# First six weight panels fetched in halves over two queues, and used in two rounds over halves of x

## The chip, the cores and the metric

The kernel runs on 8 cores of one Trainium2 chip. Every core runs the same program on its own slice of the tokens and reads all weights from HBM. The time is the device time of the slowest core in microseconds (us). The engines are TensorE (PE), VectorE (DVE), ScalarE (ACT), GpSimd (POOL) and SyncE (SP). SP and ACT can each start DMA transfers from their own queue.

## The reference, cut to what matters

One decoder layer: a norm, one wide projection into four branches and four gates, the branches' own work, their merge, cross attention and an MLP. The change touches only the beginning:

```python
h = rmsnorm(x, P['norm_mix_g'][l])
z = h @ w_in
a_u, b_h, b_b, b_c, c_uv, d_in, g_in = jnp.split(z, SPLIT_POINTS, axis=-1)
d_a, d_b = jnp.split(d_in, 2, axis=-1)
cc_ext = jnp.concatenate([cconv_prev, d_a * jax.nn.sigmoid(d_b)], axis=1)
d_c = causal_dwconv(cc_ext, cconv_w) + cconv_b
```

`rmsnorm` multiplies by `rsqrt(mean(x*x) + eps)` per token and by a gain per feature. All data is float32.

## The kernel before

**Layout.** Features lie on the 128 partitions, in 8 tiles (`KT`), tokens along the rows: `x` is 128 x 8 x 166. The weights are cut into panels of 8 x 128 x 128 (512 KB) in order of use; two neighbours are a pair (1 MB), one row of 8 KB in each partition. Each pair has a home: six in the tile `ring`, others in `extra`. PE multiplies the 8 tiles of a panel with the 8 tiles of x into one PSUM bank (one unit); six banks take turns, so unit 6 needs the bank of unit 0 read out.

**Beginning.** The first eight units are da0, db0, da1, db1, da2, db2, da3, db3, the two halves of the gated unit of branch D. They use `gx`, x times the gain without the division by the root mean square, which is applied when the banks are read. This lets PE begin before the sum of squares is known. SP sends x in two halves (tiles 0 to 3 and 4 to 7) and the first four panels in halves over the same tiles (`first`, line 396), in this order: x's first half (line 399); half panel 0; half panel 1; half panels 2 and 3 in one transfer; x's second half (line 403); for the other tiles, half panels 0 and 1 in one transfer, 2 and 3 in one; then whole pairs from the third on (`pair`, line 387). ACT's queue sends only the gains (line 748).

**PE.** After ten warm-up products (line 462) PE runs two rounds over the four panels (line 484), each over half of the tiles; every product with panel 0 waits for its tile of `gx`. Then comes the column sum over partitions of the squares (`column_sums`, line 462), whole units da2 to db3 (`unit`, line 457), and, with the normed `h`, the branch units a, bh, bc, bb, cv, cu, g.

**The others.** ACT loads a table with a dummy (line 750), squares each half of x (line 755) and takes the root (line 761). DVE makes the eight tiles of `gx` (line 927), adds the squares of eight tiles in one reduce (line 919), takes the reciprocal (line 931), scales `h` in two pieces (line 935) and then, for each c, reads da and db out of their banks times the reciprocal (lines 941 and 944), waits for ACT's sigmoid (line 771) and writes the gated product (lines 948 and 950).

All waits are written by hand with semaphores; each engine runs its list in order.

Of the kernel before, what the change touches and what calls it, by code (L numbers as in the profile page):

```python
# [64 lines left out]
V_EARLY = 2  # L65
KEY_SLOTS = 3
WARM_UP = 10
Y_TILES = (0, 3, 6, 8)
PANELS = [(n, c) for c in range(CT) for n in ("da", "db")]
PANELS += [("a", g) for g in range(CT)]  # L70
# [87 lines left out]
def build_program():  # L158
# [6 lines left out]
        return nc.dram_tensor(name, shape, F32, kind="ExternalOutput").ap()  # L165

    x_d = dram_in("x", [2, P, KT // 2, TX])
    first_d = dram_in("first", [2, 4, P, KT // 2 * P])
    mem_d = dram_in("mem", [P, KT, N_MEM])
    weights_d = dram_in("weights", [N_PAIRS - 2, P, 2 * KT * P])  # L170
    cols_d, mats_d = dram_in("cols", [P, N_COLS]), dram_in("mats", [P, N_MATS])
    kc_d, vc_d = dram_in("k_cache", [P, KT, N_MEM]), dram_in("v_cache", [P, MT, D_MODEL])
    y_d = dram_out("y", [P, KT, T])
# [9 lines left out]
        return ctx.enter_context(nc.semaphore(name))  # L183

    ring = sb("ring", [P, RING, 2 * KT * P])
    x, h, squares = sb("x_in", [P, KT, TX]), sb("h", [P, KT, TX]), sb("squares", [P, KT, TX])
# [84 lines left out]
    sgu_b = mat("sgu_b", CT * T).rearrange("p (g c) -> p g c", g=CT)  # L271
    inv_count = mat("inv_count", CT * LEN_A).rearrange("p (g c) -> p g c", g=CT)

    first_in = [sem(f"first_in{j}") for j in range(3)]
    home_in = [sem(f"home_in{i}") for i in range(HOMES)]
    x_in, x_in2, mem_got, cols_in, mats_in, mats_in2 = sem("x_in_sem"), sem("x_in2"), sem("mem_got"), sem("cols_in"), sem("mats_in"), sem("mats_in2")
    gains_in = sem("gains_in")
# [52 lines left out]
    def raw(panel):  # L330

        at = PANEL_OF[panel]
        return home(at // 2)[:, (at % 2) * KT * P:(at % 2 + 1) * KT * P]

    def has_come(panel):
        i = PANEL_OF[panel] // 2
        return home_in[HOME_OF[i]], 16 * TURN_OF[i]

    def memory_weights(j):

# [20 lines left out]
    with ctx, nc.Block() as block:  # L361

        @block.sync
        def _(sp):
            def home_is_free(i):

                if BEFORE[i] is not None:
                    for j in range(2):
                        sp.wait_ge(*has_left(2 * BEFORE[i] + j))
                if i < F1_PAIR or BEFORE[i] is not None and BEFORE[i] >= F1_PAIR:  # L370
                    return
                if HOME_OF[i] == HOME_KEYS:
# [12 lines left out]
            def pair(i):  # L385
                home_is_free(i)
                sp.dma_start(home(i), weights_d[i - 2]).then_inc(home_in[HOME_OF[i]], 16)

            half = KT // 2

            def first(s, panels, done):

                for at in range(panels[0] // 2, panels[-1] // 2 + 1):
                    inside = [n % 2 for n in panels if n // 2 == at]
                    dst = home(at).rearrange("p (b s c) -> p b s c", b=2, s=2)[:, inside[0]:inside[-1] + 1, s, :]
                    sp.dma_start(dst, first_d[s, 2 * at + inside[0]:2 * at + inside[-1] + 1].rearrange(  # L396
                        "b p c -> p b c")).then_inc(done, 16)

            sp.dma_start(x[:, 0:half, :], x_d[0]).then_inc(x_in, 16)
            first(0, [0], first_in[0])  # L400
            first(0, [1], first_in[1])
            first(0, [2, 3], first_in[2])
            sp.dma_start(x[:, half:, :], x_d[1]).then_inc(x_in2, 16)
            first(1, [0, 1], home_in[0])
            first(1, [2, 3], home_in[1])
            for i in range(2, N_PAIRS):
                pair(i)
                if i == 4:
                    sp.dma_start(cols[:, KT:], cols_d[:, KT:]).then_inc(cols_in, 16)
# [24 lines left out]

        @block.tensor
        def _(pe):
# [35 lines left out]


            for s in range(2):
                for j, (n, c) in enumerate(PANELS[0:4]):
                    if s == 0:
                        pe.wait_ge(first_in[min(j, 2)], 16)
                        w = raw((n, c)).rearrange("p (k c) -> p k c", k=KT)
                    else:
                        w = panel(n, c)  # L480
                    for k in range(s * KT // 2, (s + 1) * KT // 2):
                        if j == 0:
                            pe.wait_ge(gx_ready, k + 1)
                        ins = mm(bank((n, c))[:, 0:TX], w[:, k, :], gx[:, k, :], start=k == 0, stop=k == KT - 1)  # L484
                    if s == 1:
                        ins.then_inc(unit_done, 1)
            pe.wait_ge(x_part, 1)
            column_sums(AUX0[:, 0:TX], part_sum[:, 0:TX]).then_inc(x_sum, 1)
            for c in range(2, CT):
                unit("da", c, lambda k: gx[:, k, :], TX)  # L490
                unit("db", c, lambda k: gx[:, k, :], TX)
            pe.wait_ge(h_ready, 2)
# [252 lines left out]
        def _(act):  # L745
            f = nc.scalar.activation

            act.dma_start(cols[:, 0:KT], cols_d[:, 0:KT]).then_inc(gains_in, 16)
            act.wait_ge(consts_set, 1)
            f(soft[:, 0, 0:1], eps[:, :], ACT.Square)  # L750

            half = KT // 2
            for j in range(2):
                act.wait_ge(x_in2 if j else x_in, 16)
                f(squares[:, j * half:(j + 1) * half, :], x[:, j * half:(j + 1) * half, :],
                  ACT.Square).then_inc(x_sq, 1)

            def root(dst, src, n, summed, done):
# [150 lines left out]
        def _(dve):  # L909
# [13 lines left out]

            half = KT // 2
            for k in range(KT):
                dve.wait_ge(x_in2 if k >= half else x_in, 16)
                v.tensor_scalar(gx[:, k, :], x[:, k, :], col("norm_mix_g", k), None, ALU.mult).then_inc(gx_ready, 1)
            dve.wait_ge(x_sq, 2)
            feature_sum(part_sum[:, 0:TX], squares[:, :, :], x_part)
            dve.wait_ge(x_std, 1)  # L930
            link(v.reciprocal(rstd[:, :], rstd[:, :]))
            dve.wait_ge(gx_ready, KT)
            for j in range(2):
                part = slice(j * half, (j + 1) * half)
                v.tensor_tensor(h[:, part, :], gx[:, part, :], over_tiles(rstd[:, :], half),
                                ALU.mult).then_inc(h_ready, 1)

            for c in range(CT):
# [4 lines left out]
                dve.wait_ge(*is_done(("db", c)))  # L943
                v.tensor_tensor(sig[:, c % 2, :], bank(("db", c))[:, 0:TX], rstd[:, :],
                                ALU.mult).then_inc(out_sem(("db", c)), 1)
                dve.wait_ge(sig_ready, c + 1)
# [3 lines left out]
                v.tensor_tensor(d_ext[:, c, EXT_D - DEC_L:], glu[:, c % 2, HALO + TOK:], sig[:, c % 2, HALO + TOK:],  # L950
                                ALU.mult).then_inc(d_in_ready, 1)
            def memory_square_sum():
                dve.wait_ge(mem_sqd, 1)
                feature_sum(mrstd[:, :], mem_sq, mem_part)
# [444 lines left out]
```

## Time and profile before

| what | value |
|---|---|
| median of 3 runs | 395.22 us (395.18 to 420.84) |
| profiled execution, its own time | 394.98 us |
| its span, slowest core (core 7) | 393.4 us |
| spans of the 8 cores | 392.3 to 393.4 us |
| PE busy | 383.7 us (98%) |
| DVE, ACT, POOL busy | 152.2, 89.9, 64.9 us |
| read from HBM | 101.70 MB |

The span is the time from the first to the last instruction on one core; the time holds 1.6 us more around it. In the rows below, PE, DVE, ACT and POOL are busy rows of the engines, ACTq and SPq are the instructions with which ACT and SP start a transfer. Transfers are not rows of their own: their issue has a start, and the landing is given as the time from that start to the semaphore.

### The profile page before, as it was taken

The page shows a single profiled execution, that of the slowest core. Times are in us where ns is not written, and L with a number is a line of the kernel's source. Part 1 is how long each engine was busy: PE and PEld are TensorE (multiplying, and loading weights), DVE is VectorE, ACT ScalarE, POOL GpSimd, SP SyncE. Part 2 cuts the span into 40 slices and gives each one's busy share as a digit, 9 for nine tenths or more (in the row PEclk, how much of TensorE's full clock was granted, in tenths as well). Part 3 has the DMA queues.
Part 4 walks back from the last instruction along what each step waited for, and adds up shares of the span by engine and source line. Part 5 has one row for each costly group of instructions (what it writes and reads, how often), then busy time and mean ns, then how long its engine had stood idle before and what let it go on. Part 6 is the DMA issues. An engine that isn't in the chain of part 4 may idle for free.

```text
span 393.4 us, 8569 instructions; the slowest of 8 cores (392.3 to 393.4 us)
## 1 busy us (share of the span) xinstructions
PE 383.7 (98%) x3101; PEld 374.3 (95%) x3101; DVE 152.2 (39%) x361; ACT 89.9 (23%) x209; POOL 64.9 (16%) x136
## 2 busy tenths in 40 slices
PE   7999999999999999999999999999999999999993
PEld 7899999999999988999999978999999999999992
DVE  1452988619926376334423265133111110000102
ACT  2121103343344472003111461211111112000000
POOL 0004884012000000133320000022222220000000
PEclk9999999999999999999999999999999999999998
DMA  7999999999997399588896899068999999860001
GB/s 192 327 335 334 341 333 343 320 343 346 339 336 285 96 298 318 219 267 302 273 321 218 297 289 333 21 220 274 317 332 345 341 348 330 303 202 2 1 2 57
DMA packets 16808, 103.28 MB, mean 262 GB/s; under 512 B 1888, under 2 KB 3296, under 8 KB 4864
## 3 DMA queue, kind: packets, MB, share of 16 engines
q1 hardware_dynamic: 16224, 102.53, 78.4%
q8 instruction: 26, 0.43, 0.4%
q10 hardware_dynamic: 544, 0.21, 0.2%
q14 instruction: 14, 0.11, 0.1%
HBM read 101.70 MB, written 1.03 MB: 261 GB/s over the span
## 4 chain that ended last, share of the span: by engine, by line
PE 95%; DMA 2%; SPq 1%; DVE 0%; issue 0%; ACT 0%; DVEq 0%; ACTq 0%
PE ps L457 54%; PE ps L739 15%; PE ps L612 8%; PE ps L588 4%; PE ps L572 4%; DMA ring<-first 2%; PE ps L573 2%; PE ps L589 2%; PE ps L484 1%; PE ps L624 1%; PE ps L704 1%; PE ps L654 1%; PE ps L462 1%; SPq L396 0%; PE ps L688 0%
## 5 line engine op out<-in xcount | busy, mean ns | idle before, releaser
L457 PE MATMUL ps<-h,ring 128*128 128x136 f32 (+2 forms) x640 | 76.8, 280 | 0.0
L457 PEld LDWEIGHTS ps<-h,ring 128*128 128x128 f32 x640 | 75.8, 189 | 0.1
L457 PE MATMUL ps<-h,extra 128*128 128x136 f32 (+1 forms) x384 | 45.6, 278 | 0.0
L457 PEld LDWEIGHTS ps<-h,extra 128*128 128x128 f32 x384 | 45.1, 189 | 0.0
L989 DVE SCALAR_TENSOR_TENSOR conv<-d_ext,cols_s,conv 128x166 f32<-128x166 f32 x120 | 42.9, 430 | 0.0
L739 PE MATMUL ps<-big,ring 128*128 128x136 f32 x320 | 37.6, 279 | 0.0
L739 PEld LDWEIGHTS ps<-big,ring 128*128 128x128 f32 x320 | 37.3, 190 | 0.0
L457 PE MATMUL ps<-x_in,extra 128*128 128x136 f32 x256 | 30.1, 278 | 0.0
L457 PE MATMUL ps<-x_in,ring 128*128 128x136 f32 x256 | 30.0, 278 | 0.0
L457 PEld LDWEIGHTS ps<-x_in,extra 128*128 128x128 f32 x256 | 29.9, 189 | 0.0
L612 PE MATMUL ps<-branch,ring 128*128 128x136 f32 x256 | 29.8, 279 | 0.0
L457 PEld LDWEIGHTS ps<-x_in,ring 128*128 128x128 f32 x256 | 29.8, 189 | 0.0
L612 PEld LDWEIGHTS ps<-branch,ring 128*128 128x128 f32 x256 | 29.7, 190 | 0.1
L1273 POOL TENSOR_TENSOR squares<-squares 128x136 f32<-128x136 f32 x20 | 8.9, 445 | 120.6 <-ACT squares L857 120.6
L1177 DVE TENSOR_TENSOR big<-big 128x136 f32<-128x136 f32 x32 | 9.7, 304 | 47.0 <-ACT big L767 46.8
L457 PE MATMUL ps<-merged,ring 128*128 128x136 f32 x224 | 26.3, 279 | 0.0
L457 PEld LDWEIGHTS ps<-merged,ring 128*128 128x128 f32 x224 | 26.1, 190 | 0.0
L1282 POOL TENSOR_TENSOR big<-big,mrstd 128x136 f32<-128x136 f32 x32 | 15.1, 471 | 44.5 <-DVE big L1177 44.5
L739 PE MATMUL ps<-big,extra 128*128 128x136 f32 x192 | 22.4, 279 | 0.0
L739 PEld LDWEIGHTS ps<-big,extra 128*128 128x128 f32 x192 | 22.3, 190 | 0.0
L767 ACT ACTIVATE big<-ps 128x136 f32<-128x136 f32 x32 | 9.1, 284 | 50.0 <-PE ps L457 50.0
L1108 DVE TENSOR_TENSOR x_in<-ps,x 128x136 f32<-128x136 f32 x7 | 2.1, 300 | 47.0 <-PE ps L739 47.0
(195 smaller groups left out, 448.2 us busy)
## 6 DMA issues: line engine op xcount, KB each, us to landing
ring<-weights SPq DMA_DIRECT2D x64, 1024.0 KB, 12.2
extra<-weights SPq DMA_DIRECT2D x26, 1024.0 KB, 17.6
ring<-first SPq DMA_DIRECT2D x3, 512.0 KB, 9.6
big<-mem SPq DMA_DIRECT2D x1, 1024.0 KB, 23.6
k_cache_s<-k_cache SPq DMA_DIRECT2D x1, 1024.0 KB, 10.2
v_cache_s<-v_cache SPq DMA_DIRECT2D x1, 1024.0 KB, 12.6
x_in<-x SPq DMA_DIRECT2D x2, 332.0 KB, 5.6
mats_s<-mats SPq DMA_DIRECT2D x1, 608.0 KB, 24.4
```

Of the source, the lines that this page charges most:

```text
L457: ins = mm(bank((n, i))[:, 0:width], w[:, k, :], rhs(k), start=k == 0, stop=k == KT - 1)
L572: mm(both, hi[:, k, :], mem_pair[:, :, k, :], start=k == 0, stop=False)
L573: ins = mm(out[:, 0:N_MEM], lo[:, k, :], mem_hi[:, k, :], start=False, stop=k == KT - 1)
L588: mm(both, mem_hi[:, k, rows], w[:, :, :, k, :], start=k == 0, stop=False)
L589: ins = mm(both[:, 0], mem_lo[:, k, rows], w[:, 0, :, k, :], start=False, stop=k == KT - 1)
L612: ins = mm(bank(("p", 2 * i + s))[:, 0:T], w[:, CT * s + c, :], branch[:, CT * b + c, :], start=c == 0, stop=c == CT - 1)
L739: ins = mm(bank(("f2", m))[:, 0:T], w[:, k, :], hidden[:, n, :], start=n == 0 and m < KT - 1, stop=n == FT - 1)
L767: f(dst, bank(unit)[:, 0:width], func, **kw).then_inc(out_sem(unit), 1)
L989: ins = v.scalar_tensor_tensor(out=out, in0=seen, scalar=col("cconv_w", i * CT + c), in1=out, op0=ALU.mult, op1=ALU.add)
L1177: v.tensor_tensor(tile, tile, tile, ALU.mult).then_inc(hidden_ready, 1)
L1273: link(g_.tensor_tensor(squares[:, 0, 0:T], squares[:, 0, 0:T], squares[:, m, 0:T], ALU.add))
L1282: g_.tensor_tensor(hidden[:, n, :], hidden[:, n, :], inv_ms, ALU.mult).then_inc(hid_scaled, 1)
```

## The change

The first six panels, da0 to db2, are brought in halves, each half panel (256 KB) a transfer with a semaphore of its own. Half panels 0, 2 and 4 of each round go by ACT's queue behind the gains, 1, 3 and 5 by SP's queue, as x does. Both rounds run over six panels; the column sum stands ahead of panel 3 in the second round. DVE adds the squares of x's first half into one more tile of `squares` ahead of `gx`'s tile 4, and the later reduce takes five tiles in place of eight. DVE reads da0, db0, da1 and db1 out of their banks before it scales `h`, and the gated products follow one step behind the readings. Of ACT's list, the six transfers stand ahead of the table load.

```diff
+FIRST = 6
-    first_d = dram_in("first", [2, 4, P, KT // 2 * P])
+    first_d = dram_in("first", [2, FIRST, P, KT // 2 * P])
-    x, h, squares = ..., sb("squares", [P, KT, TX])
+    x, h, squares = ..., sb("squares", [P, KT + 1, TX])
-    first_in = [sem(f"first_in{j}") for j in range(3)]
+    first_in = [[sem(f"first_in{s}_{j}") for j in range(FIRST)] for s in range(2)]
...
             sp.dma_start(x[:, 0:half, :], x_d[0]).then_inc(x_in, 16)
-            first(0, [0], first_in[0])
-            first(0, [1], first_in[1])
-            first(0, [2, 3], first_in[2])
+            for j in range(1, FIRST, 2):
+                first(0, j)
             sp.dma_start(x[:, half:, :], x_d[1]).then_inc(x_in2, 16)
-            first(1, [0, 1], home_in[0])
-            first(1, [2, 3], home_in[1])
-            for i in range(2, N_PAIRS):
+            for j in range(1, FIRST, 2):
+                first(1, j)
+            for i in range(FIRST // 2, N_PAIRS):
                 pair(i)
...
             for s in range(2):
-                for j, (n, c) in enumerate(PANELS[0:4]):
+                for j, (n, c) in enumerate(PANELS[0:FIRST]):
+                    if s == 1 and j == 3:
+                        pe.wait_ge(x_part, 1)
+                        column_sums(AUX0[:, 0:TX], part_sum[:, 0:TX]).then_inc(x_sum, 1)
+                    pe.wait_ge(first_in[s][j], 16)
...
-            pe.wait_ge(x_part, 1)
-            column_sums(AUX0[:, 0:TX], part_sum[:, 0:TX]).then_inc(x_sum, 1)
-            for c in range(2, CT):
+            for c in range(FIRST // 2, CT):
                 unit("da", c, lambda k: gx[:, k, :], TX)
                 unit("db", c, lambda k: gx[:, k, :], TX)
...
             act.dma_start(cols[:, 0:KT], cols_d[:, 0:KT]).then_inc(gains_in, 16)
+            for s in range(2):
+                for j in range(0, FIRST, 2):
+                    first(s, j)
             act.wait_ge(consts_set, 1)
...
             for k in range(KT):
+                if k == half:
+                    dve.wait_ge(x_sq, 1)
+                    link(v.tensor_reduce(squares[:, half, :], squares[:, 0:half, :].rearrange("p k t -> p t k"),
+                                         AX_X, ALU.add))
                 dve.wait_ge(x_in2 if k >= half else x_in, 16)
                 v.tensor_scalar(gx[:, k, :], x[:, k, :], col("norm_mix_g", k), None, ALU.mult).then_inc(gx_ready, 1)
             dve.wait_ge(x_sq, 2)
-            feature_sum(part_sum[:, 0:TX], squares[:, :, :], x_part)
+            feature_sum(part_sum[:, 0:TX], squares[:, half:, :], x_part)
...
+            d_values(0)
+            d_values(1)
             dve.wait_ge(gx_ready, KT)
             for j in range(2):
                 part = slice(j * half, (j + 1) * half)
                 v.tensor_tensor(h[:, part, :], gx[:, part, :], over_tiles(rstd[:, :], half),
                                 ALU.mult).then_inc(h_ready, 1)
+            d_product(0)
+            for c in range(2, CT):
+                dve.wait_ge(d_in_ready, c - 1)
+                d_values(c)
+                d_product(c - 1)
+            d_product(CT - 1)
```

`d_values(c)` is the two readings of lines 941 and 944, `d_product(c)` the two products of lines 948 and 950, with their waits.

## Rows read from the trace of the kernel before

**Rows 1.** The page's head, and its chain that ended last, by engine.

```profile
span 393.4 us, 8569 instructions; the slowest of 8 cores (392.3 to 393.4 us)
...
PE 95%; DMA 2%; SPq 1%; DVE 0%; issue 0%; ACT 0%; DVEq 0%; ACTq 0%
```

**Rows 2.** PE's waits: line, releaser, total us, times, longest us.

```profile
PE ps L484 <- DMA ring<-first: 1.4, 2, 1.0
```

**Rows 3.** Timeline of PE, 6 to 28 us: start, us, operation, count [idle before].

```profile
6.29 3.06 PE L484 MATMUL ps<-wide,ring 128*128 128x166 f32 x16 [0.17 <-issue]
9.74 2.50 PE L484 MATMUL ps<-wide,ring 128*128 128x166 f32 x16 [0.39 <-DMA ring<-first]
13.22 4.76 PE L484 MATMUL ps<-wide,ring 128*128 128x166 f32 x32 [0.98 <-DMA ring<-first]
17.82 0.44 PE L462 MATMUL ps<-part_sum,ones 128*128 128x166 f32 x2
18.10 9.21 PE L457 MATMUL ps<-wide,ring 128*128 128x166 f32 x64
...
27.14 8.43 PE L457 MATMUL ps<-h,ring 128*128 128x152 f32 x64
```

**Rows 4.** Timeline of the transfers' issues by ACT and SP, 0 to 7 us.

```profile
1.06 0.42 ACTq L748 DMA_DIRECT2D cols_s<-cols  x1
...
1.50 1.36 SPq L396 DMA_DIRECT2D ring<-first  x3
...
2.91 0.46 SPq L403 DMA_DIRECT2D x_in<-x  x1
3.42 0.95 SPq L396 DMA_DIRECT2D ring<-first  x2
4.41 2.22 SPq L387 DMA_DIRECT2D ring<-weights  x3
```

**Rows 5.** The page's DMA issues: count, KB each, median us to landing.

```profile
ring<-first SPq DMA_DIRECT2D x3, 512.0 KB, 9.6
...
x_in<-x SPq DMA_DIRECT2D x2, 332.0 KB, 5.6
...
ring<-first SPq DMA_DIRECT2D x2, 256.0 KB, 4.8
```

**Rows 6.** Line 403, x's second half: its time to landing.

```profile
DMA to landing us min/median/max: 7.8/7.8/7.8
```

**Rows 7.** Line 396, the five transfers of half panels: times to landing.

```profile
DMA to landing us min/median/max: 4.5/7.2/10.5
```

**Rows 8.** Line 387, the first three pairs: issues in ns, times to landing.

```profile
L387 SPq DMA_DIRECT2D ring<-weights x3: 505/579/1052, 4.4 to 6.1; - x3
...
DMA to landing us min/median/max: 12.9/14.9/17.7
```

**Rows 9.** Timeline of ACT and DVE, 1 to 22 us, the lines that the change moves.

```profile
1.57 1.28 ACT L750 ACT_TABLE_LOAD   x1 [1.57 <-DVE ones L914]
...
4.62 0.76 ACT L755 ACTIVATE squares<-x_in 128x664 f32<-128x664 f32 x1 [1.55 <-DMA x_in<-x]
...
10.77 0.95 DVE L927 TENSOR_SCALAR wide<-x_in,cols_s 128x166 f32<-128x166 f32 x4 [4.91 <-DMA x_in<-x]
11.63 2.40 DVE L919 TENSOR_REDUCE part_sum<-squares 128x166 f32<-128x1328 f32 x1
...
18.86 1.19 DVE L931 RECIPROCAL rstd<-rstd 128x166 f32<-128x166 f32 x1 [4.83 <-ACT rstd L761]
...
21.76 0.33 DVE L941 TENSOR_TENSOR wide<-ps,rstd 128x166 f32<-128x166 f32 x1
```

**Rows 10.** Windows: engines' busy us and counts; last: PE clock, DMA share, GB/s.

```profile
4.60:5.10 0.50, 0.50 (x5) 0.50 (x4) 0.20 (x1) 0.48 (x1) 0.00 (x0) 1.00 0.17 29
5.10:7.00 1.90, 1.73 (x8) 1.46 (x8) 0.76 (x4) 0.28 (x1) 0.00 (x0) 1.00 0.91 218
...
11.00:13.00 2.00, 1.24 (x9) 0.99 (x8) 2.00 (x5) 0.51 (x1) 0.00 (x0) 1.00 0.99 323
...
23.00:30.00 7.00, 7.00 (x54) 7.00 (x53) 3.57 (x16) 2.41 (x7) 0.58 (x3) 1.00 0.98 335
```

More of the change, by code:

```diff
@@ L167, in build_program @@
     x_d = dram_in("x", [2, P, KT // 2, TX])
-    first_d = dram_in("first", [2, 4, P, KT // 2 * P])
+    first_d = dram_in("first", [2, FIRST, P, KT // 2 * P])
     mem_d = dram_in("mem", [P, KT, N_MEM])
-    weights_d = dram_in("weights", [N_PAIRS - 2, P, 2 * KT * P])
+    weights_d = dram_in("weights", [N_PAIRS - FIRST // 2, P, 2 * KT * P])
     cols_d, mats_d = dram_in("cols", [P, N_COLS]), dram_in("mats", [P, N_MATS])
@@ L185, in build_program @@
     ring = sb("ring", [P, RING, 2 * KT * P])
[L186 removed]
+    x, h, squares = sb("x_in", [P, KT, TX]), sb("h", [P, KT, TX]), sb("squares", [P, KT + 1, TX])
     x1, x2 = sb("x1", [P, KT, T]), sb("x2", [P, KT, T])
@@ L333, in raw, with half_home @@
         return home(at // 2)[:, (at % 2) * KT * P:(at % 2 + 1) * KT * P]
+    def half_home(s, j):
+        return home(j // 2).rearrange("p (b s c) -> p b s c", b=2, s=2)[:, j % 2, s, :]
     def has_come(panel):
         i = PANEL_OF[panel] // 2
-        return home_in[HOME_OF[i]], 16 * TURN_OF[i]
+        if i < FIRST // 2:
+            return first_in[1][PANEL_OF[panel]], 16
+        return home_in[HOME_OF[i]], 16 * (TURN_OF[i] - (HOME_OF[i] < FIRST // 2))
     def memory_weights(j):
@@ L386, in pair, with first @@
                 home_is_free(i)
-                sp.dma_start(home(i), weights_d[i - 2]).then_inc(home_in[HOME_OF[i]], 16)
+                sp.dma_start(home(i), weights_d[i - FIRST // 2]).then_inc(home_in[HOME_OF[i]], 16)
             half = KT // 2
[L391 to L397, printed above, removed]
+            def first(s, j):
+                sp.dma_start(half_home(s, j), first_d[s, j]).then_inc(first_in[s][j], 16)
             sp.dma_start(x[:, 0:half, :], x_d[0]).then_inc(x_in, 16)
-            first(0, [0], first_in[0])
-            first(0, [1], first_in[1])
-            first(0, [2, 3], first_in[2])
+            for j in range(1, FIRST, 2):
+                first(0, j)
             sp.dma_start(x[:, half:, :], x_d[1]).then_inc(x_in2, 16)
-            first(1, [0, 1], home_in[0])
-            first(1, [2, 3], home_in[1])
-            for i in range(2, N_PAIRS):
+            for j in range(1, FIRST, 2):
+                first(1, j)
+            for i in range(FIRST // 2, N_PAIRS):
                 pair(i)
@@ L474, in _ @@
             for s in range(2):
-                for j, (n, c) in enumerate(PANELS[0:4]):
[L476 to L480, printed above, removed]
+                for j, (n, c) in enumerate(PANELS[0:FIRST]):
[3 more added lines that the diff above has]
+                    pe.wait_ge(first_in[s][j], 16)
+                    w = raw((n, c)).rearrange("p (k c) -> p k c", k=KT)
                     for k in range(s * KT // 2, (s + 1) * KT // 2):
@@ L746, in _, with first @@
             f = nc.scalar.activation
+            def first(s, j):
+                act.dma_start(half_home(s, j), first_d[s, j]).then_inc(first_in[s][j], 16)
             act.dma_start(cols[:, 0:KT], cols_d[:, 0:KT]).then_inc(gains_in, 16)
+            for s in range(2):
+                for j in range(0, FIRST, 2):
+                    first(s, j)
             act.wait_ge(consts_set, 1)
@@ L754, in _ @@
                 act.wait_ge(x_in2 if j else x_in, 16)
-                f(squares[:, j * half:(j + 1) * half, :], x[:, j * half:(j + 1) * half, :],
+                f(squares[:, j * (half + 1):j * (half + 1) + half, :], x[:, j * half:(j + 1) * half, :],
                   ACT.Square).then_inc(x_sq, 1)
@@ L928, in _, with d_values @@
             dve.wait_ge(x_sq, 2)
-            feature_sum(part_sum[:, 0:TX], squares[:, :, :], x_part)
+            feature_sum(part_sum[:, 0:TX], squares[:, half:, :], x_part)
             dve.wait_ge(x_std, 1)
             link(v.reciprocal(rstd[:, :], rstd[:, :]))
[L932 to L938, printed above, removed]
+            def d_values(c):
                 dve.wait_ge(*is_done(("da", c)))
@@ L945, in _, with d_product @@
                                 ALU.mult).then_inc(out_sem(("db", c)), 1)
+            def d_product(c):
                 dve.wait_ge(sig_ready, c + 1)
@@ L951, in _ @@
                                 ALU.mult).then_inc(d_in_ready, 1)
+            d_values(0)
+            d_values(1)
+            dve.wait_ge(gx_ready, KT)
+            for j in range(2):
+                part = slice(j * half, (j + 1) * half)
+                v.tensor_tensor(h[:, part, :], gx[:, part, :], over_tiles(rstd[:, :], half),
+                                ALU.mult).then_inc(h_ready, 1)
+            d_product(0)
[4 more added lines that the diff above has]
+            d_product(CT - 1)
             def memory_square_sum():
@@ L1360 @@
             "x": in_halves(feature_major(np.concatenate([padded[c * TOK:c * TOK + HALO + TOK], arr(x_sample)[c]]))),
-            "first": np.ascontiguousarray(weights[0:2].reshape(2, P, 2, 2, KT // 2 * P).transpose(3, 0, 2, 1, 4)
-                                          ).reshape(2, 4, P, KT // 2 * P),
+            "first": np.ascontiguousarray(weights[0:FIRST // 2].reshape(FIRST // 2, P, 2, 2, KT // 2 * P).transpose(
+                3, 0, 2, 1, 4)).reshape(2, FIRST, P, KT // 2 * P),
             "mem": feature_major(np.concatenate([mem[c * OWN_MEM:], mem[:c * OWN_MEM]])),
-            "weights": weights[2:],
+            "weights": weights[FIRST // 2:],
             "cols": np.ascontiguousarray(np.concatenate([shared_cols] + own_states, axis=1)),
```

## The prediction

> **What bounds the kernel now.** Read the page's head and its chain first. PE holds 95% of the chain that ended last, DMA 2% [rows 1]: almost the whole span is PE working without a break, so a change can take out only time in which PE waits. The list of what PE waited for says where that is: the panels of line 484 waited 1.4 us for the early weights, and that is its only wait for a transfer in the span [rows 2]. So everything this change can bring lies before the first unit that runs free.
>
> PE's timeline shows that stretch [rows 3]. Names: round 0 works on tiles 0 to 3 of x, round 1 on tiles 4 to 7, (s,j) is the half of panel j for round s; panel 0 is da0, 1 is db0, and so on to 5 = db2; x0 and x1 are the halves of x. Four whole units, da2 to db3, take 27.14 - 18.10 = 9.04 us, 2.26 a panel and 1.13 a half panel. From the first panel at 6.29 to unit da2 at 18.10 PE has eight half panels (9.04) and one column sum (18.10 - 17.82 = 0.28) to do, 9.32 of 11.81 us. **2.49 us are lost**: 0.98 is the gap before 13.22, the rest shorter ones before panels 1 and 2 and the ends of groups.
>
> The issues say what is late [rows 4]. SP had issued all five `first` transfers by 4.4 us, so the issuing is not what they wait for. Their landings follow from issue plus time to landing [rows 4 to 7]. A half of x has 332 KB, a half panel 256 KB. In KB up to and with the transfer, in queue order: (0,0) 588 KB, 1.50 + 4.5 = 6.0 us; (0,1) 844 KB, 7.05 (the two of 256 KB have a median of 4.8, so 5.1 after an issue at about 1.96); (0,2) and (0,3) 1356 KB, 2.44 + 7.2 = 9.6; x1 1688 KB, 2.91 + 7.8 = 10.7; (1,0) and (1,1) 2200 KB, 3.42 + 9.6 = 13.0; (1,2) and (1,3) 2712 KB, 3.9 + 10.5 = 14.4. The pairs behind them [rows 8]: pair 2 3736 KB, 4.41 + 12.9 = 17.3; pair 3 4760 KB, about 5.5 + 14.9 = 20.4; pair 4 6.1 + 17.7 = 23.8. This list is the price list of the case: what lands when, by the bytes ahead of it. PE finishes four half panels in 4.5 us and then stands until (1,0) has come; there is too little work on x0 to cover the transfers.
>
> **The change part by part.**
>
> *Six panels a round.* PE's total work stays: twelve half panels in place of eight, two whole units fewer, the same 0.28 for the sum. Round 0 grows from 4.52 to 6.78 us, so its end moves from about 10.8 (6.29 + 4.52, if nothing waits) to 13.07. With no wait left, both rounds and the sum would end at 6.29 + 12 x 1.13 + 0.28 = 20.13. Before, the same work was done when unit da3 could begin, at 18.10 + 2 x 2.26 = 22.62. The most that can be won is the 2.49 us above.
>
> *The start.* x0 and (0,0) together are 588 KB, and both had landed by 6.0 in one queue. In two queues they share the stretch, but neither can be later than both. The gain pass costs 0.95 / 4 = 0.24 for a tile [rows 9]; so PE starts at about 6.3, as now.
>
> *x1, the term that decides.* Round 1 needs x1, which now has x0, (0,1), (0,3), (0,5) ahead of it on SP, while ACT's queue moves its six halves. Lower end: the transfers keep the order of need, so that x1 is the 2200th KB: 13.0 by the price list. Upper end: the two queues get equal bytes; SP has moved 332 + 768 + 332 = 1432 KB when x1 is in, ACT as much less about 96 KB for starting one issue later (0.44 us at 218 GB/s), some 2768 KB in all: 14.4 plus 56/1024 of the 2.9 us to pair 2, 14.6. The windows show something that could shift this: from 4.60 to 5.10 the queue moves 29 GB/s and from 5.10 to 7.00 218, against 323 later [rows 10]. A second queue with work at that moment could fill the hole; at 320 GB/s that would be 145 KB and 194 KB, 1.1 us of transfer. I take equal shares, nearest to what two queues filled at the same time should do, with half of the hole filled: 14.6 - 0.55 = **14.0**. Then 0.35 for the first tile's gain pass and the semaphores, and round 1 begins at 14.35, ends with the sum at 14.35 + 6.78 + 0.28 = 21.41. **The gain is 22.62 - 21.41 = 1.2 us.** With the ends 13.0 and 14.6 it is 2.2 and 0.6.
>
> *A rule that speaks against it.* The row first: SP's issues take 0.43 us and the transfers follow each other at 0.8 us for 256 KB at 320 GB/s, so the issue rate is not what a second queue relieves [rows 4, 10]. The Trainium skill, page "DMA: Bandwidth & Descriptors", section "Issuing engines are not separate DMA queues", says that transfers started from several engines run on the same 16 DMA engines, interleave, and save only issue time. By that rule the hole stays and x1 comes at 14.6, a gain of 0.6; by the row of the hole it may be up to 1.1 us earlier. No run here has two loaded queues side by side.
>
> *Inside round 0.* (0,1) is now at most the 1080th KB (588 on SP, 492 on ACT): 7.05 + 236/512 x 2.55 = 8.2, while PE wants it at 6.3 + 1.13 = 7.4. A stop of 0.3 to 0.8 us, but round 0 then ends at 13.4 to 13.9, still before 14.35: x1's wait covers it. (0,3), (0,5) and all of round 1 come before PE wants them by the same list; (1,1) is the closest, about the 3224th KB, 15.9, or 15.3 with the hole half filled, wanted at 14.35 + 1.13 = 15.5.
>
> *ACT's queue.* Six issues of 0.43 to 0.47 stand behind the one at 1.06 [rows 4], and behind them wait the table load (1.28), its one-column dummy and the square of x0 (0.76) [rows 9]: ACT is free at 4.3, the square done at about 6.6, the new reduce of four tiles (2.40 x 4/8 = 1.2) at 7.8. DVE puts it ahead of tile 4's gain, which waits for x1 until 14.0 anyway. Should every issue cost 1.05 us, the longest of SP's three weights issues [rows 8], the reduce ends at 11.3: still hidden. Cover gone, it costs PE one for one.
>
> *The sum and the banks.* The column sum moves ahead of panel 3 of round 1 and starts at 14.35 + 3 x 1.13 = 17.74. Its input: x1 14.0, gains to 15.0, reduce of five tiles 1.5, 16.5; margin 1.2. Unit da3 uses da0's bank, which DVE now frees before it scales h: from the sum's start to the end of the reciprocal 20.05 - 17.82 = 2.23, plus 0.33, with hand-over 2.7 [rows 3, 9]; da3 comes 0.28 + 3 x 1.13 = 3.67 after the sum's start. Margin 1.0, so nothing. h, which took 1.7 from the reciprocal's end at 20.05 to the next row at 21.76, comes behind four bank readings now: 19.97 + 1.3 + 1.7 = 23.0, wanted at 21.41 + 4.52 = 25.9.
>
> *Weights behind.* As many bytes stand ahead of pair 3 as before: 20.4. da3 wants it at 21.41; margin 1.0. It caps the gain at about 22.62 - 20.5 = 2.1. Pair 4 lands at 23.8 and is wanted at 27.14 - 1.2 = 25.9. Pair 2's 2 KB runs in place of 8 KB: 323 GB/s where halves moved, 335 where pairs did [rows 10], 4% of 1 MB, 0.1 us, inside the terms. The granted clock is 1.00 (2.4 GHz) in all these windows and PE only loses gaps, so I cost the clock at nothing.
>
> **Sum.** The profiled execution took 394.98 us, its span 393.4, so 1.6 lie around the span [rows 1]; less 1.2 that is 393.8. The median of the runs is 395.22, 0.24 above it: **394.0**.
>
> **Rivals.**
>
> *Second queue shares and brings nothing (0.20).* As above with no filling, or ACT's halves run ahead: if ACT gets strict precedence, x1 is the 2968th KB, 14.4 + 256/1024 x 2.9 = 15.1. For it: ACT's six halves are queued by 4.3 us, and x1 is the fifth on SP. Against: all six of round 0 are needed first in any order. Time 394.6 to 395.2.
>
> *All waits gone (0.15).* The hole is filled and x1 comes by 13.3; the gain stops at pair 3's landing, 2.1 (2.5 if that comes earlier too). For it: 29 GB/s in the hole. Against: x1 must land 1.3 us earlier than equal shares give by the price list. Time 392.7 to 393.4.
>
> *Slower: the two queues disturb each other (0.10).* Place: x1 on SP's queue. It decides once x1 lands after 22.62 - 7.06 - 0.35 = 15.2; each us past that costs one. At equal shares 2180 KB land between 6.0 and x1; the price list gives them 8.6 us, 260 GB/s, and 15.2 is reached at 243. If 218 GB/s, the lowest row with halves moving, held throughout, they would take 10.2 us, x1 would come at 16.2 and the time be 395.2 + 1.0 = 396.2. Against it: 323 GB/s with halves moving at 11 to 13 us [rows 10].
>
> **Chances.** The forecast, 393.4 to 394.6, has 0.55; nothing gained 0.20, all gained 0.15, slower 0.10. The range 392.7 to 395.5 takes in the first three and the near part of the last. About 2% (8 us) is what a measurement of this kernel can tell from no change, and no case reaches it: within 2% 0.97, faster 0.01, slower 0.02 for a second effect that I do not see.
>
> **What would show it.** Right: PE starts at 6.3, stops up to 0.8 us before panel 1, stops again before tile 4 with DVE's gain released by x1 at 13.0 to 14.6, and then runs on; da3 begins at about 21.4; no wait of PE on DVE at da3. Wrong: a wait at da3 on da0's bank or on pair 3, an ACT square of x1 or a DVE gain that starts late behind the issues, x1 after 15.2, or PE waits for weights beyond 30 us. Time won at da3 that is missing at the end would show as new waits in PE's list.

## The result and the profile after

| | before | after |
|---|---|---|
| median of the ten runs of each, made side by side | 395.51 us | 397.69 us |
| ratio of the two, 95% interval | | 1.0052 [1.0039, 1.0065] |
| profiled execution, its own time | 394.98 us | 396.48 us |
| its span, slowest core | 393.4 us | 394.9 us (core 1) |

The change makes the kernel slower by half a per cent, some 2.1 us, where a gain of 1.2 us was forecast; the predicted range ended at 395.5. By the mark of 2% this is no change. The ratios, here and below, leave out executions in which cores of a die ran at a lower clock for a long stretch, as the kernel before has them too; without these the two medians are 395.2 and 397.5 us, and some ratios rest on few runs. The profiled execution is the quickest of the kernel after, and 1.50 us above that of before.

The page's head, its PE row and its chain by engine, after:

```profile
span 394.9 us, 8582 instructions; the slowest of 8 cores (392.2 to 394.9 us)
...
PE 383.7 (97%) x3101; PEld 374.8 (95%) x3101; DVE 152.0 (38%) x362; ACT 89.6 (23%) x209; POOL 65.0 (16%) x136
...
PE 96%; DMA 2%; DVE 0%; issue 0%; ACT 0%; DVEq 0%; ACTq 0%
```

PE is busy for 383.7 us as before, so nothing here can be told from busy time. PE's waits (line, releaser, total, times, longest) and PE's timeline of core 1:

```profile
PE ps L486 <- DMA ring<-first: 2.9, 1, 2.9
```

```profile
8.40 11.96 PE L486 MATMUL ps<-wide,ring 128*128 128x166 f32 x72 [2.88 <-DMA ring<-first]
20.20 0.44 PE L464 MATMUL ps<-part_sum,ones 128*128 128x166 f32 x2
20.48 3.55 PE L486 MATMUL ps<-wide,ring 128*128 128x166 f32 x24
23.87 4.40 PE L459 MATMUL ps<-wide,ring 128*128 128x166 f32 x30
```

The two waits of [rows 2, 3] are gone: from its start PE runs both rounds in one piece. But it starts at 8.40 in place of 6.29, and the nine half panels (72 products) take 11.96 us. The same view of core 4, with the same instructions:

```profile
7.61 10.41 PE L486 MATMUL ps<-wide,ring 128*128 128x166 f32 x72 [1.49 <-DMA ring<-first]
...
21.52 4.68 PE L459 MATMUL ps<-wide,ring 128*128 128x166 f32 x32
```

Core 4 takes 10.41 us, reaches da3 at 21.52 (forecast 21.41), and its span is 392.2, 1.2 below the slowest of before: the forecast's gain, on one core of eight, and by luck. It started 1.3 us later than forecast, and x1, in at 12.9, never stopped it. The windows of core 1 tell the difference (the column after the five engines is the granted clock, then DMA share and GB/s):

```profile
7.00:8.00 1.00, 0.00 (x0) 0.00 (x0) 0.21 (x1) 0.69 (x2) 0.00 (x0) 1.00 0.95 303
8.00:9.00 1.00, 0.60 (x2) 0.63 (x3) 1.00 (x1) 0.00 (x0) 0.00 (x0) 0.58 0.93 313
9.00:10.00 1.00, 1.00 (x6) 1.00 (x5) 0.07 (x1) 0.00 (x0) 0.00 (x0) 0.50 0.78 243
10.00:11.00 1.00, 1.00 (x5) 1.00 (x4) 0.00 (x0) 0.00 (x0) 0.00 (x0) 0.50 0.98 310
11.00:12.00 1.00, 1.00 (x6) 1.00 (x6) 0.00 (x0) 0.00 (x0) 0.00 (x0) 0.71 0.97 335
12.00:13.00 1.00, 1.00 (x10) 1.00 (x9) 0.00 (x0) 0.00 (x0) 0.00 (x0) 1.00 1.01 323
```

PE stood idle for 2.88 us, then the granted clock was 0.50, the lower level of 1.2 GHz, and PE did 5 or 6 products in a microsecond in place of 10. Seven of the eight cores fell so after idle stretches of 2.3 to 3.2 us. In the kernel before no core did, and core 4, idle for 1.49 us, did not.

**The sum of core 1** against core 7 of before: start +2.11 (8.40 - 6.29); gaps -2.49; clock +1.63, as what is left (8.40 + 12 x 1.13 + 0.28 is 22.24, and da3 came at 23.87; the 72 products took 1.55 longer than core 4's). That is +1.25 at da3 (23.87 - 22.62), of 1.5 in the span.

Why the start is late, from the issues of `first` in core 1 at 1.5 us, ACT's (0,0):

```profile
L750 ACTq DMA_DIRECT2D ring<-first x1: 447/447/447, 1.5 to 1.5; - x1
...
  PE ps L486: 2.9, 1
...
DMA to landing us min/median/max: 6.6/6.6/6.6
```

and SP's (0,1):

```profile
L400 SPq DMA_DIRECT2D ring<-first x1: 419/419/419, 1.5 to 1.5; - x1
...
DMA to landing us min/median/max: 6.0/6.0/6.0
```

Both were started at 1.51. (0,1), which nobody needs yet, landed at 7.5 and (0,0), which PE waits for, at 8.1; before, (0,0) landed at 6.0 [rows 7]. What each queue moved from 4.0 to 8.15 us (packets, MB, share of the time of the 16 DMA engines; q1 carries SP's transfers, q10 ACT's):

```profile
q10 hardware_dynamic: 252, 0.47, 49.6%
q1 hardware_dynamic: 257, 0.47, 45.7%
```

In the kernel before, SP's queue had this stretch to itself. The halves of x:

```profile
L402 SPq DMA_DIRECT2D x_in<-x x1: 388/388/388, 1.1 to 1.1; - x1
L405 SPq DMA_DIRECT2D x_in<-x x1: 643/643/643, 2.9 to 2.9; - x1
...
DMA to landing us min/median/max: 3.1/6.6/10.1
```

x0 was there at 1.06 + 3.1 = 4.2, x1 at 2.9 + 10.1 = 13.0. The last half panel, (1,5), landed at 5.0 + 12.3 = 17.3, when pair 2 landed before with as many bytes ahead of it [rows 8]: the second queue has moved nothing faster.

### The profile page after: what moved, and what is told of

Its sections match the earlier page's. It is cut to its first block, busy times and chain, and to the rows that moved or that the text cites. A ratio compares the mean times of both kernels' runs of the same rounds, so it can differ in the third digit from the quotient of the medians.

```text
span 394.9 us, 8582 instructions; the slowest of 8 cores (392.2 to 394.9 us)
## 1 busy us (share of the span) xinstructions
PE 383.7 (97%) x3101; PEld 374.8 (95%) x3101; DVE 152.0 (38%) x362; ACT 89.6 (23%) x209; POOL 65.0 (16%) x136
## 4 chain that ended last, share of the span: by engine, by line
PE 96%; DMA 2%; DVE 0%; issue 0%; ACT 0%; DVEq 0%; ACTq 0%
PE ps L459 53%; PE ps L739 15%; PE ps L612 8%; PE ps L588 4%; PE ps L486 4%; PE ps L572 4%; PE ps L573 2%; PE ps L589 2%; DMA ring<-first 2%; PE ps L624 1%; PE ps L704 1%; PE ps L654 1%; PE ps L464 1%; PE ps L688 0%; PE ps L660 0%; DVE rstd L1209 0%
## 5 line engine op out<-in xcount | busy, mean ns | idle before, releaser
L1306 POOL TENSOR_TENSOR big<-big,mrstd 128x136 f32<-128x136 f32 x32 | 15.1, 472 | 44.5 <-DVE big L1201 44.5
```

The costliest lines, as they stand in the source:

```text
L1306: g_.tensor_tensor(hidden[:, n, :], hidden[:, n, :], inv_ms, ALU.mult).then_inc(hid_scaled, 1)
```

## The experiments

**The clock alone.** Ten more warm-up products close the idle stretch; nothing else differs from the kernel after.

```diff
-WARM_UP = 10
+WARM_UP = 20
```

> The changed kernel with 20 warm-up products in place of 10, so that PE has work until about 8.3 us. Theory (the first half panel comes 2 us late, and the idle time before it lets the granted clock fall to 1.2 GHz for some 3.6 us): the first half panel is still used at 7.6 to 8.6 us, the clock stays at 1.00 on all cores from 8 to 12 us, unit da3 starts at 8.4 + 12 x 1.13 + 0.28 = 22.2 us where it now starts at 23.9, and the time falls by 1.7 us to about 395.5 (ratio to before 0.998 to 1.001). Rival (the clock's fall is covered by later waits, and only the late start or other parts of the change cost): 396.8 or more.

Ratio 1.0008 [0.9999, 1.0017]; spans 392.7 to 393.9. No core fell: the granted clock is 1.00, and from 9 to 10 us all cores do 9 or 10 products. Core 0's timeline, with the longest warm-up:

```profile
1.51 7.51 PE L464 MATMUL ps<-ones 128*128 128x128 f32 x40 [1.51 <-DVE ones L921]
8.86 10.34 PE L486 MATMUL ps<-wide,ring 128*128 128x166 f32 x72
19.03 0.44 PE L464 MATMUL ps<-part_sum,ones 128*128 128x166 f32 x2
19.31 3.55 PE L486 MATMUL ps<-wide,ring 128*128 128x166 f32 x24
22.71 4.68 PE L459 MATMUL ps<-wide,ring 128*128 128x166 f32 x32
```

PE begins even later here than on core 1 of the kernel after, and da3 comes 1.2 us earlier. From 1.0052 to 1.0008 are 0.44%, 1.7 us: the clock is most of the loss, and the late start with full clock leaves no gain.

**Which half is late.** SP takes the even half panels, ACT the odd ones.

```diff
-            for j in range(1, FIRST, 2):      (SP, both rounds)
+            for j in range(0, FIRST, 2):
-                for j in range(0, FIRST, 2):  (ACT)
+                for j in range(1, FIRST, 2):
```

> The changed kernel with the queues' shares exchanged: half panels 0, 2 and 4 of each round on SP's queue, 1, 3 and 5 on ACT's. Theory (two loaded queues take turns, so the first two half panels come together whichever queue carries which): (0,0) lands at 6.9 to 7.5 us, as SP's (0,1) does in the change, PE starts at 7.2 to 7.8, the clock falls on some cores, time 395 to 397. Rival (ACT's queue is slow by itself, or starts later): (0,0) lands at 6.0, PE starts at 6.3, the clock stays, time 393.5 to 394.

Ratio 1.0031 [1.0012, 1.005], from three comparable runs. (0,0), now on SP's queue right behind x0, landed at 1.5 + 6.0 = 7.5 on most cores, and PE started at 7.3 to 8.4. So it is not ACT's queue that is slow: (0,0) is late on either queue while (0,1) is started beside it. Five of eight cores took 12.0 to 12.1 us for the block, four of them with a fall in the granted clock:

```profile
7.65 12.08 PE L486 MATMUL ps<-wide,ring 128*128 128x166 f32 x72 [1.87 <-DMA ring<-first]
```

That is core 5, after 1.87 us of idleness; core 2, after 2.24, ran the same block in 10.41. The length of the idle stretch alone does not decide. (The fifth slow core, 0, is taken up in the last section.)

**The kernel before with one transfer moved.** (0,0) by ACT's queue behind the gains, all else as before.

```diff
-            first(0, [0], first_in[0])
...
             act.dma_start(cols[:, 0:KT], cols_d[:, 0:KT]).then_inc(gains_in, 16)
+            act.dma_start(...(0,0)...).then_inc(first_in[0], 16)
```

> The kernel before with one part of the change alone: half panel (0,0) goes by ACT's queue behind the gains, everything else stays. Theory: (0,0) lands at 7.5 to 8.1 us beside (0,1) in place of 6.0, PE idles 2 to 3 us and most cores fall to 1.2 GHz for some 3.6 us; four half panels started at 8.2 end at about 14.5 where round 1 started at 13.2; time 396.5 (ratio 1.003). Rival (the late start hides behind the wait for the second round, and the clock does not fall): 395.2 to 395.5, no change.

One comparable run, 395.83, so no ratio: neither the theory's 396.5 nor the rival's 395.5. The trace is of another execution; PE started at 7.25 to 8.35 on all its cores. So moving this one transfer, which leaves (0,1) to start beside it, is enough for the late start. On core 7 that cost nothing: it started last, kept its pace (10 products from 9 to 10 us) and has a span of 392.5 (before: 392.3 to 393.4). Core 6, at half pace until 14 us, has 395.6. What the move costs in the kernel's time stays open.

**The order of issue, first try.** ACT sends what is needed later, SP the first halves in order of need.

```diff
-            for j in range(1, FIRST, 2):
+            for j in range(4):
                 first(0, j)
...
-            for s in range(2):
-                for j in range(0, FIRST, 2):
-                    first(s, j)
             act.wait_ge(consts_set, 1)
             f(soft[:, 0, 0:1], eps[:, :], ACT.Square)
+            for s, j in ((0, 4), (0, 5), (1, 0), (1, 2), (1, 4)):
+                first(s, j)
```

> ScalarE's queue keeps five of the halves, but starts them in PE's order of need: SyncE sends x0, (0,0), (0,1), (0,2), (0,3), x1, (1,1), (1,3), (1,5); ScalarE sends (0,4), (0,5), (1,0), (1,2), (1,4) behind its table load and dummy, from about 3.1 us. Theory (transfers land in the order in which they were issued, whichever queue, at one pace): (0,0) lands by 6.3 as in one queue, PE starts at 5.5 to 6.7 on all cores, da3 begins at 20.4 to 21.9 on cores without a single late transfer, the bytes up to pair 2 are in at about 17.3, ratio 0.998 to 1.001 as with one queue. Rival (a loaded second queue as such delays round 0): PE stops more than 1 us inside round 0 on most cores, ratio 1.003 or more.

Ratio 1.0044 [1.0027, 1.0062]: by its numbers the rival. But the edit did not do what it was to do. ACT's first issue, (0,4), on core 1, and what it took to land:

```profile
L750 ACTq DMA_DIRECT2D ring<-first x1: 334/334/334, 1.6 to 1.6; - x1
...
DMA to landing us min/median/max: 6.0/6.0/6.0
```

It was to stand behind the table load (1.58 to 2.86) and the dummy, but was started at 1.64, beside the table load. So (0,4) went right behind (0,0), and both landed together, (0,0) at 1.51 + 6.0 = 7.5. PE started at 7.1 to 8.1 and stopped again for the halves that (0,4) and (0,5) had come ahead of. On cores 3 and 6 the clock fell; cores 4 and 1 were at half pace from their start until 11 and 14 us (last section).

**The same with sixteen warm-up products.**

> The same with sixteen warm-up products in place of ten, so that PE begins at about 7 with more of the halves landed and comes to (0,0) without an idle stretch. Theory: the short stops inside round 0 vanish, the granted clock stays at 1.00 on more cores, da3 begins at 21 to 22, spans 391.5 to 393, ratio 0.997 to 0.999 with little spread. Rival (the late single transfers fall on round 1 and cost what they did, and the warm-up only adds): cores with a stop of over 1.5 us ahead of round 1 stay, ratio 1.001 or more.

Ratio 1.0026 [1.0016, 1.0036], nine runs within 396.3 to 397.0. The clock stayed at 1.00 and PE at full pace, but all cores stopped two to four times up to the end of round 0, the wait for (0,0) counted, 1.1 to 2.4 us in sum, and da3 began at 23.3 to 24.0: the rival's ratio, though from stops in round 0 and not from single late transfers.

**The order of issue, held.** As "first try", and ACT waits for its dummy before the first of the five.

```diff
-            f(soft[:, 0, 0:1], eps[:, :], ACT.Square)
+            f(soft[:, 0, 0:1], eps[:, :], ACT.Square).then_inc(act_free, 1)
+            act.wait_ge(act_free, 1)
```

In the text below, "the last but one" is the first try.

> As the last but one, with one difference: ScalarE waits for its own dummy to end (about 3.1 us) before it starts its first half panel, (0,4); before, its issues ran beside the table load from 1.64 us on, so that (0,4) was started 0.13 us behind (0,0) and landed with it at 7.6. Theory (landings follow the order of issue across both queues): (0,0) has nothing beside it again and lands by 6.3, PE starts at 5.5 to 6.7 on all cores, da3 begins at 20.4 to 22.5 on cores without a single late transfer, ratio 0.998 to 1.002. Rival (a second queue with halves in it delays round 0 whenever they are started): (0,0) lands at 7 or later, PE stops more than 1 us in all in round 0 on most cores, ratio 1.003 or more.

Ratio 1.0017 [1.0006, 1.0027], inside the theory's numbers. ACT's first half panel is issued at 3.13; (0,0) lands at 1.5 + 3.4 to 4.8, and PE starts at 5.9 to 6.6 on all cores. Core 2:

```profile
6.15 2.63 PE L486 MATMUL ps<-wide,ring 128*128 128x166 f32 x16
9.09 3.63 PE L486 MATMUL ps<-wide,ring 128*128 128x166 f32 x24 [0.30 <-DMA ring<-first]
12.93 1.37 PE L486 MATMUL ps<-wide,ring 128*128 128x166 f32 x8 [0.22 <-DMA ring<-first]
14.54 3.63 PE L486 MATMUL ps<-wide,ring 128*128 128x166 f32 x24 [0.24 <-DMA ring<-first]
...
21.68 4.68 PE L459 MATMUL ps<-wide,ring 128*128 128x166 f32 x32
```

With 1.6 us between the first half panels of the two queues the late start is gone, with five halves still on ACT's queue. What makes the profiled execution slow is one core, core 1 (span 395.7, the others at most 393.5):

```profile
16.18 5.30 PE L486 MATMUL ps<-wide,ring 128*128 128x166 f32 x24 [1.97 <-DMA ring<-first]
```

(1,0), issued at 4.0 on ACT's queue, landed at 15.9, 2 us behind (1,1), issued at 3.85 on SP's; PE stood, and the clock fell (5.30 in place of 3.63).

**ACT's halves held longer.** SP sends x0, (0,0), (0,1), (0,3), (0,5), x1 and its own of round 1, ACT the other five after its square of x0.

```diff
-            for j in range(1, FIRST, 2):      (SP, round 0)
+            for j in (0, 1, 3, 5):
...
+                if j == 0:
+                    for s, n in ((0, 2), (0, 4), (1, 0), (1, 2), (1, 4)):
+                        first(s, n)
```

> Two queues, but the first two half panels alone: SP sends x0, (0,0), (0,1), (0,3), (0,5), x1, (1,1), (1,3), (1,5); ACT sends (0,2), (0,4), (1,0), (1,2), (1,4) only after its square of x0, at about 5 us. Theory (what is in flight beside the first half panel decides its landing, and an idle PE the clock): (0,0) lands at 5 to 6 us, PE starts by 6.3, the clock stays at 1.00 on all or nearly all cores, the 3736th KB still lands at about 17.3, da3 starts at 20.4 to 21.5, time 393.5 to 394.5 (ratio 0.997 to 0.999). Rival (a loaded second queue delays round 0 whenever it comes in): PE stops for over 1 us inside round 0 or before round 1, da3 at 22 or later, ratio 1.00 or more.

Ratio 1.0133 [1.012, 1.0146]. PE started at 5.9 to 6.7 on all cores, then stood 3.0 to 4.0 us for (0,2), and on six cores the clock fell. Core 3, PE and the issue of (0,2):

```profile
13.16 8.51 PE L486 MATMUL ps<-wide,ring 128*128 128x166 f32 x48 [3.94 <-DMA ring<-first]
```

```profile
L750 ACTq DMA_DIRECT2D ring<-first x1: 335/335/335, 4.6 to 4.6; - x1
...
DMA to landing us min/median/max: 8.4/8.4/8.4
```

(0,2) was first on its queue, yet landed at 13.0, beside (1,1), which SP had started at 3.84, and 1.1 us ahead of (1,3), started at 4.32. What the queues of core 3 moved from 4.6 to 8.9 us, and from 9.5 to 13:

```profile
q1 hardware_dynamic: 521, 1.00, 78.3%
q10 hardware_dynamic: 1, 0.00, 0.5%
```

```profile
q1 hardware_dynamic: 311, 0.57, 51.5%
q10 hardware_dynamic: 280, 0.52, 49.2%
```

The Trainium skill, page "DMA: Bandwidth & Descriptors", section "Queues, rings and completion order", says that each DMA engine alternates between the queue rows that have work, a packet at a time. The trace agrees from 9.5 us on, where both queues move about as much. But ACT's packets began to move only some 4 us after the issue, and what held them is open.

**All on one queue.** SP sends all twelve halves in order of need, with x1 between the rounds; ACT sends only the gains.

```diff
-            for j in range(1, FIRST, 2):      (SP, both rounds)
+            for j in range(FIRST):
-            for s in range(2):                (ACT)
-                for j in range(0, FIRST, 2):
-                    first(s, j)
```

> The changed kernel with all twelve half panels on SP's queue in order of use (x0, six halves, x1, six halves); ACT sends only the gains. Theory (sharing with ACT's queue makes the first half panel late): (0,0) lands at 6.0 us as before the change, PE starts at 6.3, the clock stays at 1.00, x1 lands as the 2200th KB at 13.0, da3 starts at 20.4 to 20.9, time 393.3 (ratio about 0.995). Rival (other parts of the change cost: 2 KB runs, the split sum, the order on DVE): 396 or more. Second rival (the second queue is what brought x1 at 13.0): x1 at 14 or later and da3 at 21.5 to 22.

Ratio 1.0007 [0.9989, 1.0025], runs of 394.2 to 396.8. PE started at 5.5 to 6.7. Cores 1 to 7 have spans of 391.2 to 393.1 (before: 392.3 to 393.4); core 0 has 395.2. Core 3 and core 0:

```profile
6.26 10.65 PE L486 MATMUL ps<-wide,ring 128*128 128x166 f32 x72 [0.72 <-DMA ring<-first]
...
20.41 4.68 PE L459 MATMUL ps<-wide,ring 128*128 128x166 f32 x32
```

```profile
15.68 5.13 PE L486 MATMUL ps<-wide,ring 128*128 128x166 f32 x24 [2.37 <-DMA ring<-first]
...
24.32 3.98 PE L459 MATMUL ps<-wide,ring 128*128 128x166 f32 x27
```

Core 3 gains 2.2 us at da3 against core 7 of before. On core 0 (1,0) landed at 4.8 + 10.6 = 15.4, and the stop of 2.37 brought the clock down again (5.13 for three half panels). The time is that of the slowest core.

**Fewer, larger transfers on one queue.** Seven in place of twelve for the halves.

```diff
...
+            for j, n in ((0, 1), (1, 1), (2, 2), (4, 2)):
+                first(0, j, n)
...
+            for j in range(0, FIRST, 2):
+                first(1, j, 2)
```

> All half panels on SP's queue as with one queue, but in seven transfers in place of twelve: (0,0), (0,1), (0,2) with (0,3), (0,4) with (0,5), then after x1 three of two half panels. Theory (in the one-queue run the losses were single late transfers such as (1,0) on one core, and they come from the queue being full of small transfers, whose issues took 0.6 to 0.7 us each): pairs are issued 3 us earlier, fewer cores stop before round 1, most cores start da3 at 20.4 to 21.5, ratio 0.996 to 0.998. Rival (late single transfers come from the memory side, whatever their number): times scatter as with one queue, ratio 0.999 to 1.002.

Ratio 1.0026 [1.0011, 1.004]; the profiled run took 394.72 with spans of 391.8 to 393.2, but half of the runs had one core above 394. Fewer transfers did not take the late ones away: the rival's outcome.

**One queue and fourteen warm-up products**, to keep the clock up.

> One queue, SyncE's, for all twelve halves, with fourteen warm-up products in place of ten, so that PE is idle for less time before (0,0) and the clock has no idle stretch to fall after. Theory (the loss in the run with ten came from one core that stood still for 2.4 us before round 1 and then ran at 1.2 GHz): PE starts at 6 to 7, pair 3 at 20.5 to 21 is what da3 waits for, spans 391.5 to 393.5, ratio 0.997 to 0.999. Rival (the late transfers come as before and each costs its stop, whatever the warm-up): one core at 394 or more in the profiled run, ratio 1.000 or more.

Ratio 0.9999 [0.9986, 1.0012]; eleven comparable runs, ten of 394.2 to 395.4 and one of 397.3. PE started at 6.6 to 7.4, spans 391.5 to 393.4: about where the theory had them, yet its ratio was missed. The slowest, core 2, now waits at da3 for pair 3:

```profile
22.93 4.76 PE L459 MATMUL ps<-wide,ring 128*128 128x166 f32 x32 [1.77 <-DMA ring<-weights]
```

**(0,0) ahead of the gains** on ACT's queue, else as the kernel after; and the same with fourteen warm-up products.

```diff
+            first(0, 0)
             act.dma_start(cols[:, 0:KT], cols_d[:, 0:KT]).then_inc(gains_in, 16)
...
```

> The changed kernel with one thing moved: ACT issues half panel (0,0) ahead of the gains, at 1.06 us in place of 1.51, so that it is issued together with x0 and ahead of (0,1). Theory (transfers of both queues land about in the order of their issue, so (0,0) was late because (0,1) was issued with it): (0,0) lands at 5 to 6 us, PE starts at 6.0 to 6.6 and does not idle over 1 us before it, the granted clock stays at 1.00 on nearly all cores, da3 starts at 20.5 to 21.8 where it starts at 23.9, time 393.5 to 394.7, ratio to before 0.996 to 0.999. Rival (a loaded ACT queue is late whatever the order, or x0 or the gains come late instead): PE starts at 7 or later, the clock falls on most cores, ratio 1.003 or more.

> The same with 14 warm-up products in place of 10, which end at about 6.9 us. Theory: PE starts 0.5 us later, but short waits inside round 0 vanish, since more half panels have landed by then; da3 as with 10 products or up to 0.5 later, ratio 0.997 to 1.000, and fewer cores whose clock falls. Rival (the warm-up's length is simply added): 0.8 us above the other kernel of this pair.

Ratios 1.0056 [1.0037, 1.0075] and 1.0048 [1.0031, 1.0066]. Both theories were missed; PE started at 7.1 to 9.8 in the first and at 7.3 to 9.6 in the second. The wait moved: in the first, (0,0) landed at 5.0 to 7.9, but x0, beside which it was now started, came at 4.9 to 7.6 (kernel after: 4.1 to 5.0), the gains, 4 KB started at 1.5, took up to 7.7 us, and PE waited for DVE's first gain pass. Core 0 of the first:

```profile
9.67 13.34 PE L486 MATMUL ps<-wide,ring 128*128 128x166 f32 x72 [3.83 <-DVE wide L939]
```

Even these 4 KB came only when what was started before them was in: on this core at 9.0, (0,1) at 7.9.

## Why the prediction was wrong

**"The start" failed.** It said that x0 and (0,0), 588 KB, would be there by 6.0 because "neither can be later than both", and that PE starts at about 6.3. What (0,0) shared with was (0,1), started at the same 1.51 on the other queue. x0, (0,0) and (0,1) are 844 KB, and the price list that the prediction had gives 7.05 for these, not 6.0. Measured were 7.5 and 8.1. That (0,1) started beside it is the cause is shown by the held run, where the first half panels of the two queues were issued 1.6 us apart and (0,0) landed at 4.9 to 6.3; by the swapped run, where (0,0) was late on SP's queue too; and by the equal 0.47 MB that the two queues moved from 4.0 to 8.15. The prediction shared the pace when it counted x1's bytes, and not for (0,0). Why the two halves were in only by 7.4 to 8.3 over two queues, when the one-queue run had them by 6.8 to 7.9, is not settled.

**The clock failed**, costed at nothing because "PE only loses gaps". No core of before fell, where the start was early and the gaps lay apart. But its rows already held a slow stretch: the first 16 products took 3.06 us, the next 16 took 2.50 [rows 3]; of the first, PE did 4 from its start to 7.0 us and 5 from 7.5 to 8.0. So about half a microsecond of the 2.49 called lost to gaps was pace; the 1.00 of the windows says nothing of it (see the last section). The late start made one gap of 2.9 us, and the clock fell after it: 1.63 us on core 1, about 1.7 by the run with twenty warm-up products. The prediction treated a late start as a shift; it was also a lower clock.

Both together give the miss. Round 1 was to begin at 14.35; 8.40 + 6.78 is 15.18, 0.83 later, and the clock adds 1.63: 21.41 + 0.83 + 1.63 = 23.87, the da3 of core 1, as it must be with 1.63 taken as the rest.

**The rest held**, but for the count of x1's bytes. The two stops that the prediction named, before panel 1 and before tile 4, did not come, as PE began late. *x1* landed at 13.0, the lower end, not the 14.0 taken. Equal shares were not the mistake. On core 1 the queues moved, from 4.0 to 13.0:

```profile
q10 hardware_dynamic: 637, 1.17, 48.2%
q1 hardware_dynamic: 640, 1.25, 46.4%
```

Until 4.0, however, x0 had gone nearly alone (0.42 MB on SP's queue, 0.01 on ACT's), where the prediction let ACT's queue move all but 96 KB as much as SP's from the first byte. With (1,0), which landed 0.2 us behind x1, 2456 KB were in and not 2768; the price list gives 13.7 for these. The order of issue, with 2200 KB up to x1, gives the measured 13.0, and which of the two set it is open. *The second queue* brought no pace: 3736 KB by 17.3 in both kernels, and the hole stayed (94 GB/s from 5.0 to 5.5). The Trainium skill, page "DMA: Bandwidth & Descriptors", section "Issuing engines are not separate DMA queues", says that transfers started by several engines run on the same 16 DMA engines and interleave; the trace agrees, by the equal shares above. *ACT's queue* held it longer than forecast, with issues of up to 1.19 us, and the square of x0 was done at 7.7 (6.6); DVE's reduce took 1.28 and ended at 9.1, long before x1: hidden. *The banks*: no wait at da3 on core 1:

```profile
22.60 0.33 DVE L947 TENSOR_TENSOR wide<-ps,rstd 128x166 f32<-128x166 f32 x1 [0.17 <-DVE rstd L942]
```

da0's bank was read from 22.60 on, da3 began at 23.87. *Pair 3* landed at 5.7 + 15.1 = 20.8 (20.4) and was waited for only where PE was quicker, in the one-queue runs.

**The slower rival** had the right sign and the wrong place: it put the disturbance at x1 beyond 15.2, and x1 came two microseconds before that. The condition that decided, a transfer of the second queue beside the first one that PE needs, stood in no rival.

Where the forecast gain is, if the start and the clock are mended: over the comparable runs the median core of the one-queue kernel has a span of 391.9, 1.0 below the kernel before's 392.9. But the mean of the slowest cores is 393.7, against 393.4. PE without slack has little left that hides a late transfer, and the slowest of eight cores sets the time. No run was faster than before by more than its interval.

## What to carry to other kernels

Before a transfer is moved to another queue, list what will be issued in the same moment on all queues, and price the first transfer that an engine waits for with all of them ahead of it: here the pace was shared, and 1.6 us between the first half panels made the difference. A later start of TensorE is not only a shift: where it lengthens an idle stretch, look whether the clock holds, and price a fall from a core that had one (1.6 to 1.7 us here). With eight cores, slack in front of TensorE that looks like loss on the median core can cover a late transfer on the slowest: taking it out gained 1.0 us on the one and nothing on the other.

## What the runs showed of the hardware

- Once packets of both queues move, the queues get about equal shares (kernel after, core 1: 1.25 and 1.17 MB from 4.0 to 13.0 us). Yet landings keep nearly to the order of issue across the queues, as a queue's first packets can come late: (0,0) of the kernel after, issued at 1.51, began to move at 3.6 us (core 1); (0,4) of the held run, issued at 3.13, at 7.3 (core 1); (0,2) of the held-longer run, issued at 4.61, at 8.8 (core 3).
- ACT starts transfers while its table load runs, ahead of an activation that precedes them in the program (first try: 1.64, the load 1.58 to 2.86). A wait on that activation holds them.
- The granted clock of the windows reads 1.00 also where the trace has no entry of the clock, and there it tells nothing of PE's pace. In the first try, core 1's first entry is at 13.76 us; until then PE did half the products that it did a microsecond later:

```profile
9.00:10.00 1.00, 1.00 (x5) 0.86 (x4) 0.00 (x0) 0.00 (x0) 0.00 (x0) 1.00 0.60 145
...
14.00:15.00 1.00, 1.00 (x10) 1.00 (x9) 0.00 (x0) 0.00 (x0) 0.00 (x0) 1.00 0.91 323
```

The swapped run's core 0 (first entry 10.98, block 12.00 us) and the one-queue run's core 6 (10.48, 12.28) show the same. In the kernel before, the first entries are at 4.6 to 7.7 us, on core 7 at 7.45.

- Transfers land some 2 us or more late on one core in some executions, in one queue or two, grouped or not. In the one-queue run's core 0, (1,0) and the halves behind it came late, with a DMA share of 0.66 to 0.78 from 12 to 15 us; in the held run's core 1, where (1,0) came 2 us behind (1,1), it was near 1. The cause stays open.
